# Input loaded in two column halves with six weight tiles between them, an early ScalarE table load, and side work placed in pairs of steps

## The edit

x arrives as two column halves of all 256 rows instead of two row blocks of all columns. The second half is issued behind the tile of step 3 of the first pair stage, so six weight tiles lie between the halves, and the small load of sub_g moves two steps on. TensorE waits for the first half before the first transposition and for the second before the fifth. The squares of x now wait for both halves. ScalarE issues a copy of a [128, 2] array as soon as the first small load is there, which brings its function table, and goes on when that copy is done. In c_g and x_c the side work of steps k and k+1 stands together before step k; in all other streams it stays where it was.

```diff
-        x_in = [sem(f"x_in{b}") for b in range(NB)]
+        x_in = [sem(f"x_in{half}") for half in range(2)]
...
+        table_set = sem("table_set")
...
-            for b in range(NB):
-                sp.dma_start(x[:, b, :], xw[:, b, :]).then_inc(x_in[b], 16)
+            def load_x(half):
+
+                cols = slice(half * HALF, (half + 1) * HALF)
+                sp.dma_start(x[:, :, cols], xw[:, :, cols]).then_inc(x_in[half], 16)
+
+            load_x(0)
...
                 if at == ("own", 0, 3):
+                    load_x(1)
+                elif at == ("own", 0, 5):
                     sp.dma_start(sub_g, t["sub_g"]).then_inc(sub_g_in, 16)
...
             def turn_x(i):
-                if i == 0:
-                    for b in range(NB):
-                        pe.wait_ge(x_in[b], 16)
+                if i % (KT // 4) == 0:
+                    pe.wait_ge(x_in[i // (KT // 4)], 16)
                 turn("xT", i, [x[:, b, k * P:(k + 1) * P] for k in (2 * i, 2 * i + 1) for b in range(NB)])
...
             def stream(name):
                 for k in range(steps(name, KT)):
-                    solo_side(name, k)
+                    if name not in WITH_HALO:
+                        solo_side(name, k)
+                    elif k % 2 == 0:
+                        solo_side(name, k)
+                        solo_side(name, k + 1)
                     if k == 0:
                         wait_for_accumulator(name)
...
             def x_squares(b):
-                act.wait_ge(x_in[b], 16)
-                if b > 0:
+                if b == 0:
+                    for half in range(2):
+                        act.wait_ge(x_in[half], 16)
+                else:
                     act.wait_ge(ssx_done, 1)
...
             def own_x():
 
-                act.wait_ge(x_in[NB - 1], 16)
                 act.wait_ge(*full_of("bias_c", 1))
...
             act.wait_ge(first_in, 16)
+            nc.scalar.activation(lam_e[:, :], pick, ACT.Copy).then_inc(table_set, 1)
+            act.wait_ge(table_set, 1)
             x_high(0)
             x_high(1)
```

## What the kernel has to compute

```python
h = _rms(x, norm1_g)                      # needs the sum of squares of a whole row of x
proj = h @ w_in                           # q, k, v of branch A and B; b_g, c_g, x_c of the convolution
out_a = _chunked_relpos_attention(qa, ka, va, a_rel_bias)
out_b = _differential_attention(...)      # sub-normalised
out_c = _short_gated_conv(bg, cg, xc, c_conv_w)      # bg * causal_conv3(cg * xc)
g_a, g_b, g_c = jnp.split(jax.nn.sigmoid(h @ w_gate + b_gate), 3, axis=-1)
x = x + (g_a * out_a + g_b * out_b + g_c * out_c) @ w_o
x = x + jnp.square(jax.nn.relu(_rms(x, norm2_g) @ w_mlp1)) @ w_mlp2
```

## Baseline

| what | value |
|---|---|
| time before, median of 3 (lowest to highest) | 968.37 us (966.76 to 968.63) |
| the profiled execution: its own time, its span | 963.48 us, 961.7 us |
| spans of the 8 cores | 958.7 to 961.7 us |
| TensorE busy | 856.7 us, 89% |
| ScalarE, VectorE, GpSimd busy | 201.3, 158.0, 33.4 us |
| the one big DMA queue | 322.20 MB, 98.2% of 16 engines' span |
| chain that ended last | TensorE 50%, DMA 48% |

### Its profile

How to read it: one execution, slowest core, us unless ns; L and a number is a source line. 1 busy time by engine, 2 the same in 40 slices (tenths; PEclk the granted TensorE clock), 3 DMA queues, 4 the chain that set the end, 5 groups by cost and what they waited for, 6 DMA issues and landing times.

```text
span 961.7 us, 11818 instructions; the slowest of 8 cores (958.7 to 961.7 us)
## 1 busy us (share of the span) xinstructions
PE 856.7 (89%) x4556; PEld 446.2 (46%) x4556; DVE 158.0 (16%) x217; ACT 201.3 (21%) x446; POOL 33.4 (3%) x25
## 2 busy tenths in 40 slices
PE   3999999999999999999999999988778777676776
PEld 1656566334655565234555458472222242242254
DVE  2342322103323223112112022011000000000000
ACT  2242633413426433523121011000000000000000
POOL 0000100300000100100040000000000000000000
PEclk9999999999999999999999999988777887999899
DMA  8999999999999999999999999999999999999996
GB/s 274 339 342 340 329 341 341 336 331 343 343 333 333 348 340 330 332 343 337 344 333 340 338 339 336 336 340 341 345 345 346 345 347 341 348 346 348 343 344 232
DMA packets 38226, 322.96 MB, mean 336 GB/s; under 512 B 4246, under 2 KB 4758, under 8 KB 5148
## 3 DMA queue, kind: packets, MB, share of 16 engines
q1 hardware_dynamic: 38172, 322.20, 98.2%
HBM read 321.93 MB, written 0.26 MB: 335 GB/s over the span
## 4 chain that ended last, share of the span: by engine, by line
PE 50%; DMA 48%; ACT 1%; issue 1%; SPq 0%; DVE 0%; ACTq 0%; DVEq 0%
DMA raw<-weights_dram 47%; PE acc_own L380 18%; PE acc_win L414 7%; PE acc_win L415 6%; PE acc_win L416 6%; PE acc_win L380 3%; PE acc_win L403 3%; PE side L427 2%; DMA x<-xw_dram 1%; PE acc_win L518 1%; PE side L502 1%; PE side L476 1%; PE side L503 1%; PE side L504 1%; PE side L529 1%; PE acc_win L390 1%
## 5 line engine op out<-in xcount | busy, mean ns | idle before, releaser
L380 PE MATMUL acc_own<-raw,own_h 128*64 128x512 f32 x896 | 208.9, 604 | 1.5 <-ACT u L779 1.5
L380 PEld LDWEIGHTS acc_own<-raw,own_h 128*64 128x64 f32 x896 | 59.9, 138 | 116.5 <-issue 115.1
L1009 DVE TENSOR_TENSOR w_lo<-raw,w_hi 128x1024 fp32r<-128x1024 f32 x64 | 78.1, 1225 | 206.0 <-ACT w_hi L741 206.0
L741 ACT ACTIVATE w_hi<-raw 128x1024 fp32r<-128x1024 f32 x64 | 67.2, 1056 | 176.3 <-PE acc_win L416 144.3
L414 PE MATMUL acc_win<-w_hi,hT_hi 128*128 128x512 f32 x256 | 103.4, 404 | 0.0
L415 PE MATMUL acc_win<-w_hi,hT_lo 128*128 128x512 f32 x256 | 99.9, 390 | 0.0
L416 PE MATMUL acc_win<-w_lo,hT_hi 128*128 128x512 f32 x256 | 99.9, 390 | 0.0
L380 PE MATMUL acc_win<-raw,kT 128*64 128x512 f32 x256 | 72.6, 717 | 25.8 <-DMA raw<-weights_dram 25.8
L380 PE MATMUL acc_own<-raw,kT 128*64 128x512 f32 x256 | 70.8, 701 | 25.0 <-DMA raw<-weights_dram 25.0
L390 PE MATMUL acc_win<-raw,kT 128*64 128x256 f32 x496 | 63.9, 413 | 25.4 <-DMA raw<-weights_dram 25.4
L380 PE MATMUL acc_win<-raw,own_h 128*64 128x512 f32 x256 | 62.4, 633 | 4.0 <-DMA raw<-weights_dram 2.1
(11 more groups left out here) (144 smaller groups left out, 553.2 us busy)
## 6 DMA issues: line engine op xcount, KB each, us to landing
raw<-weights_dram SPq DMA_DIRECT2D x209, 1024.0 KB, 15.5
raw<-weights_dram SPq DMA_DIRECT2D x47, 2048.0 KB, 18.2
x<-xw_dram SPq DMA_DIRECT2D x2, 1024.0 KB, 8.1
raw<-weights_dram SPq DMA_DIRECT2D x2, 512.0 KB, 10.8
wide<-rel_near_dram SPq DMA_DIRECT2D x1, 768.0 KB, 17.6
out_dram<-kT SPq DMA_DIRECT2D x2, 128.0 KB, 1.8
consts<-sub_g_dram SPq DMA_DIRECT2D x1, 128.0 KB, 16.7
first<-first_dram SPq DMA_DIRECT2D x1, 116.0 KB, 2.7
```

What stands on the lines that cost most here:

```text
L380: done = nc.tensor.matmul(acc[h * CHUNK:(h + 1) * CHUNK, c * N:(c + 1) * N], stationary, moving[:, (h * 2 + c) * N:(h * 2 + c + 1) * N], s ...
L741: nc.scalar.activation(w_hi[:, n % SPLIT, :], raw[:, slot_of("keys", i, k // 2), (k % 2) * HALF:(k % 2 + 1) * HALF], ACT.Copy).then_inc(sp ...
L1009: nc.vector.tensor_tensor(w_lo[:, n % SPLIT, :], raw[:, slot_of("keys", i, k // 2), (k % 2) * HALF:(k % 2 + 1) * HALF], w_hi[:, n % SPLIT, ...
```

## Measured

Run time stayed within half a per cent, up by 0.16%.

| | before | changed |
|---|---|---|
| median of 18 runs | 968.18 us | 969.92 us |
| ratio, 95% interval | | 1.0016, 1.0009 to 1.0022 |
| profiled execution: own time, span | 963.48, 961.7 us | 970.51, 968.7 us |
| mean span of the 8 cores in it | 960.6 us | 966.7 us |

The change makes the kernel about 1.5 us slower. One of the 18 runs of each kernel (1063.33 and 1044.36 us) fell into a slower state of the chip, at a lower granted clock, and the ratio is of the others. So the spans are not compared here, only places and rates.

What follows compares the result with a forecast made beforehand. It took the weights' transfer to bound the kernel nearly everywhere. A gain of 0.5 us from 480 to 500 us and a little more elsewhere made 1 to 1.5 us: 968.4 - 1.4 = 967.0 us, range 963.5 to 969.3.

Steps and rivals of the forecast that it cites:

- the paired side work: Side work of two steps put together in c_g and x_c: estimated to save TensorE perhaps another 1 to 2 us.
- the transfer bounds the kernel: Nearly everywhere: the transfer of the weights sets the time, DMA engines busy 0.99 at 338 GB/s in the pair stages.
- the change moves the same bytes, so the queue's time stays: Loading of x and weights: bytes are unchanged, and only TensorE's start is shortened.
- its chance of 0.12 of slower: Whole kernel slower by over 0.2%, through narrower rows of x and side work that waits for a bank; chance 0.12.
- TensorE starts 6 us earlier: Kernel start: first transposition about 4.9 us earlier, table load of 1.28 us off the chain, together some 6 us.
- TensorE stays ahead, as the second half lands before it is wanted: First half of the kernel: second half of x arrives before the fifth transposition, TensorE runs 6 to 8 us ahead.
- the thin stretches: Places where the queue would run dry: only there do earlier free slots help, 1 to 1.5 us in all.
- The term of 0.5 us: From 480 to 500 us: the rate returns from 329 to 338 GB/s, which gives 0.5 us.
- The 8.5 us that a tile took at least from issue to landing: From 400 to 500 us: shortest landing time of a weight tile, so two or three stand in the queue all the time.
- The rest of the 1.4 us: Other stages: a little more gain of the same sort, bringing the 0.5 us to 1 to 1.5 us.
- The stated way to the other side: First 500 us: slots hold the rate down, and it rises from 338 to about 341 GB/s, giving 4 us, 964 us.

## Afterwards

### Why the prediction was wrong

The prediction was 967.0 us from 968.4 us, a gain of 1.4 us. The kernel became slower by a factor of 1.0016 (1.0009 to 1.0022), 1.5 us.

**Main cause of the outcome.** The new loading of x costs more than the rest of the change can give. With the loading of x alone taken back, and the early table load and the paired side work left in, the kernel stood at 1.0004 (0.9995 to 1.0012) of the kernel before; with the new loading alone at 1.0021 (1.0010 to 1.0032). The traces show two things that it does: a column half, read in rows of 4 KB with gaps of 4 KB, moves more slowly than contiguous rows do; and TensorE has to wait for the weight tiles behind it, and from about then its granted clock was at the lower level for 3.4 or 6.8 us on more than half of the cores. Six further transfers of that form among the weights cost 3.2 to 5.4 us more than six of the same size in rows of 8 KB without gaps, 0.5 to 0.9 us each, from four runs of each kernel.

**Step that held: the transfer bounds the kernel.** The engines of the queue are busy for 0.99 to 1.00 of the pair stages in both kernels, and six added megabytes in the old row form cost 19.3 us, nearly what the bytes alone cost at the rate of the stage (18.6 us). The Trainium skill, HBM Reference, section Specifications (TRN2), says that the two cores of a memory domain share its bandwidth, about 358 GB/s for each when both stream; in the steady stretches of these traces a core gets 338 to 346 GB/s, below that and in accord with it.

**Step that failed: the change moves the same bytes, so the queue's time stays.** It counted bytes and not their form. The packets of the second half took 251 ns on the mean of the cores in the profiled execution, where half of a weight packet takes 386 / 2 = 193 ns; core 7 moved 188 GB/s from 27 to 33 us. By 60 us 18.13 MB had moved instead of 18.58 MB, and 0.45 MB / 338 GB/s = 1.3 us. In a second execution the packets took 216 ns and it was 0.22 MB or 0.7 us; in a kernel with the new loading alone they took 203 ns and it was 0.06 MB, nearly nothing, though that kernel lost 2 us. With the same half contiguous in memory the packets took 184 ns and the dip was gone. So the slow packets are shown, and they are not the whole loss. Narrower rows stood in the forecast only as a reason for its chance of 0.12 of slower, without a term in the sum. The Trainium skill, DMA: Bandwidth & Descriptors, section Latency and other measured facts, reports HBM copies that lose rate by the pitch between rows, for pitches from 512 KiB up, and advises a padded pitch or contiguous tiles; those pitches lie far from the 8 KB here, and what these traces show is only that closing the gaps brought the rate back.

**Step mis-sized: TensorE starts 6 us earlier.** The forecast took half the bytes for half of the 9.80 us, 4.9 us. The first transposition started 2.4 us earlier (11.9 to 9.5 us on the mean of the cores), because the first megabyte is the slow one: its packets of 4 KB took 280 ns. With the halves contiguous in memory they took 274 ns, so it goes with the start of the queue and not with the gaps; in the kernel before, the packets of 8 KB of the first 7.5 us took 526 ns, where they take 386 ns later. The table load did leave the chain, as forecast. The first own product started 3.6 us earlier instead of 6.

**Step that failed: TensorE stays ahead, as the second half lands before it is wanted.** The lead of 2.1 us at the first window step was gone four steps later: step 4 started at 45.5 us on the mean of the cores, where it had started at 43.4 us. What TensorE waited for was not x but the weight tiles that come behind its second half, for 3.0 to 6.5 us on the eight cores. A part of that is plain order: with the halves contiguous in memory and no slow packets it still waited 2.1 to 3.9 us, and 2.0 us of lead shrank to 0.4 us, as by the order of the loads the same bytes land before step 4 in either kernel. What made it late, and not merely no longer early, goes with its clock. From the wait on the granted clock was 0.50 on six of the eight cores, the level of 1.2 GHz, and an own tile took 3.68 us instead of 1.94 us. In the three executions with a late second half in rows with gaps (24 cores in all) the nine cores whose clock did not fall began the last window step of the fourth pair stage at 377.0 us on the mean, the eight that had the lower level for 3.4 us at 378.7 us, and the seven that had it for 6.8 us at 380.6 us; the kernel before began it at 377.2 us, and none of its cores had the lower level there. Half speed for 3.4 and 6.8 us costs 1.7 and 3.4 us. On the mean the changed kernel ran 2.1 us late there (379.3 us). With x in row blocks again step 4 started at 43.0 us and no clock fell. No kernel was run that keeps the wait without the fall of the clock.

**Step right in kind, too small in size: the paired side work.** The forecast gave it 1 to 2 us of TensorE. It shortened x_c from 61.7 to 58.6 us, 3.1 us, and c_g from 57.6 to 57.0 us. It gives the late TensorE room: with the new loading but without the pairing, x_c began at 378.6 us and ended at 440.2 us, and 33.24 MB moved from 400 to 500 us, where 33.65 MB moved in the kernel before, also unpaired. That is 0.41 MB or 1.2 us for the loading. The five cores of that kernel whose clock had fallen between 40 and 43 us ran at 314 to 326 GB/s from 400 to 460 us and had spans of 962.5 us on the mean, the three others 334 to 339 GB/s and 960.3 us. With the pairing the changed kernel moved as much in this stage as the kernel before (33.66 MB).

**Step that failed: the thin stretches.** The term of 0.5 us came from 329 GB/s from 480 to 500 us, read on one core. The mean of the eight cores was 337 GB/s there before the change and 337 after it, so there was nothing to win back. The 8.5 us that a tile took at least from issue to landing were also those of one core; another had 6.2 us and ran at 323 GB/s from 400 to 460 us, so the thin place was there. The rest of the 1.4 us had no row behind it. From 400 to 500 us 33.66 MB moved against 33.65 MB. With the old loading beside the pairing it was 33.83 MB, 0.5 us more than before; the time of that kernel shows no gain that can be told from the spread.

**The stated way to the other side** was that freer slots would raise the rate of the first 500 us to 341 GB/s, for 964 us. No trace shows that: from 240 to 288 us the mean of the eight cores was 337.5 GB/s before, and 339 and 337.5 in the two executions of the changed kernel. And it lay on the same side as the forecast, faster; the way to a slower kernel was only a clause.

**What stays open.** The contiguous halves took the dip away but their time, 1.0011 (1.0001 to 1.0020), does not say that they took the loss away. The halves right behind each other gave 1.0009 (0.9999 to 1.0019), and TensorE was as late as with six tiles between them. How the 1.5 us divide between the early loss of rate and TensorE's lateness was not resolved: in the three executions with a late second half in rows with gaps, 13 of the 15 cores whose clock fell had packets of 224 ns or more, and 8 of the 9 others had 176 ns or less, so the two mostly come together; the paired side work gave the late TensorE room in x_c, and the kernel still lost. Nor is it known why the rate falls on some cores and not on others, nor why the clock does: one core waited 3.4 us at a stretch and kept its clock, another lost it with a wait of 2.0 us. The 7 us between the two profiled executions are far more than the 1.5 us of the medians and are not used here.

### What to carry to other kernels

Where one saturated queue sets the time, as here, an earlier start of the compute engine bought nothing that could be measured, and a less efficient form of one transfer among hundreds could be. Price a reordered load by its row form as well as by its bytes: keep the rows long and without gaps, or lay the parts out contiguously in memory. Look for the stage in which the landing time falls lowest, for there a compute engine that is 1 or 2 us later can turn into lost transfer, and read it on all cores: one core had 8.5 us at least, another 6.2 us, in the same stage of the same execution. And where a new wait stands in front of TensorE, read its granted clock behind the wait, as the wait itself may be the smaller part of the cost.

### What the runs showed of the hardware

- The busy share of the DMA engines does not show a slow transfer: from 27 to 33 us it was 0.96 at 188 GB/s, elsewhere 0.99 at 338 GB/s. The mean time of a packet of a given size does.
- TensorE's clock fell during or within about 1 us of a wait of 2.0 to 4.7 us for a weight tile, between stretches of full work: granted clock 0.50, 1.2 instead of 2.4 GHz, for 3.4 or 6.8 us, in which an own tile took 3.68 us instead of 1.94 us. It did so on 6, 4 and 5 of the eight cores in the three executions with a late second half in rows with gaps, and on none in the two kernels with x in row blocks and nothing added. It is not tied to the gaps: with six megabytes added in rows without gaps it fell too, on seven of eight cores.
- The penalty of rows with gaps is uneven. In the kernel with the new loading alone the second half's packets took 162 to 166 ns on four cores and 233 to 249 ns on the four others, each of the first beside one of the second (cores 0 and 1, 2 and 3, and so on); from 24 to 36 us core 0 moved 350 GB/s and core 1 322 GB/s. For the first half it was the other way round, 312 to 332 ns on the first four and 222 to 232 ns on the others. In the changed kernel two cores took 341 and 356 ns. With the halves contiguous all eight took 178 to 195 ns.
- A core that moved less was often late, but not always. On core 3 of the changed kernel's second trace, 256 GB/s from 24 to 36 us, window step 4 started at 47.2 us; on core 0, 347 GB/s, at 42.9 us. But core 3 of its first trace moved 344 GB/s and started it at 46.5 us, and core 5 moved 320 GB/s and started it at 43.3 us. How a slow transfer delays the tiles behind it was not measured.
